# Conditioning products moved from attention into retention projections, with a weight place of their own

**Trace summary.** The page is one execution under the profiler, slowest core; times in us unless marked ns, Lnnn a source line. Parts: engine busy times, 40 slices in busy tenths (PEclk is TensorE's granted clock), DMA queues, the critical chain, the costliest instruction groups (busy, mean ns, idle before and its releaser), DMA issues.

```text
span 3556.4 us, 51564 instructions; the slowest of 8 cores (3521.7 to 3556.4 us)
## 1 busy us (share of the span) xinstructions
PE 3337.0 (94%) x19356; PEld 1719.1 (48%) x19697; DVE 1088.1 (31%) x2727; ACT 723.0 (20%) x1454; POOL 182.2 (5%) x346
## 2 busy tenths in 40 slices
PE   2599899989999998999999999999999999999998
PEld 2244566755665553444444444444444444444443
DVE  1255455226566653111111353110121011210113
ACT  3223566632222220000000132100010000000001
POOL 0000000000000000000000000000000000000000
PEclk9888999999999999999999999999999999999999
DMA  9852555435532348533322948998899998999975
GB/s 206 166 103 53 105 109 97 78 62 104 114 64 53 68 99 169 128 61 64 62 57 57 242 185 178 197 170 153 153 170 206 171 167 143 160 219 173 170 142 131
DMA packets 86802, 462.89 MB, mean 130 GB/s; under 512 B 11232, under 2 KB 28576, under 8 KB 35232
## 3 DMA queue, kind: packets, MB, share of 16 engines
q0 software_dynamic: 51168, 348.15, 57.0%
q1 hardware_dynamic: 35392, 111.43, 9.2%
HBM read 759.66 MB, written 48.01 MB: 227 GB/s over the span
## 4 chain that ended last, share of the span: by engine, by line
PE 86%; DMA 9%; DVE 2%; issue 2%; ACT 1%; DVEq 0%; SPq 0%; POOL 0%; ACTq 0%; POOLq 0%
PE pbk L1216 25%; PE pbk L1076 17%; PE pbk L1238 12%; PE pbk L1170 9%; PE pbk L993 6%; PE pbk L1068 4%; PE pbk L1195 4%; PE pbk L1051 2%; DMA sb_xsl<-x 2%; DMA sb_wsl<-w_mod 2%; PE pbk L1025 2%; DMA sb_wsl<-w_g 1%; DMA sb_wsl<-w_in 1%; DMA sb_wsl<-w_out 1%; PE pbk L1248 1%
## 5 line engine op out<-in xcount | busy, mean ns | idle before, releaser
L1216 PE MATMUL pbk<-sb_hT,sb_wsl 128*128 128x512 bf16 x4139 | 908.0, 379 | 6.8 <-DMA sb_wsl<-w_g 2.3
L1076 PE MATMUL pbk<-sb_hT,sb_wsl 128*128 128x512 bf16 x2998 | 678.6, 381 | 17.5 <-DVE sb_orS L1500 6.5
L1216 PEld LDWEIGHTS pbk<-sb_hT,sb_wsl 128*128 128x128 bf16 x4224 | 413.1, 98 | 500.4 <-issue 3.0
L1076 PEld LDWEIGHTS pbk<-sb_hT,sb_wsl 128*128 128x128 bf16 x3072 | 300.8, 98 | 363.2 <-issue 21.8
L1238 PE MATMUL pbk<-sb_wsl,sb_hid 128*128 128x512 bf16 x1897 | 416.3, 379 | 2.1
L1497 DVE TENSOR_TENSOR sb_hid<-pbk,sb_su 128x512 bf16<-128x512 f32 x132 | 91.1, 691 | 776.0 <-PE pbk L1216 776.0
L993 PE MATMUL pbk<-sb_wsl,sb_hT 128*128 128x512 bf16 x1106 | 301.4, 416 | 19.8 <-DVE sb_hT L1494 9.7
L1238 PEld LDWEIGHTS pbk<-sb_wsl,sb_hid 128*128 128x128 bf16 x1936 | 189.4, 98 | 228.4
L1265 ACT ACTIVATE sb_pT<-pbk 128x512 bf16<-128x512 f32 x416 | 230.4, 598 | 126.1 <-PE pbk L1025 97.6
L1265 ACT ACTIVATE sb_su<-pbk 128x512 bf16<-128x512 f32 x132 | 78.8, 597 | 787.2 <-PE pbk L1216 787.2
L1497 DVE TENSOR_TENSOR sb_tB<-pbk,sb_bcg 128x512 f32<-128x512 f32 x96 | 65.9, 687 | 427.0 <-PE pbk L1238 362.6
(11 more groups left out here) (155 smaller groups left out, 2346.6 us busy)
## 6 DMA issues: line engine op xcount, KB each, us to landing
sb_wsl<-w_g POOLq DMA_DIRECT2D x66, 1024.0 KB, 21.3
sb_wsl<-w_u POOLq DMA_DIRECT2D x66, 1024.0 KB, 21.0
sb_wsl<-w_d POOLq DMA_DIRECT2D x60, 1024.0 KB, 9.2
sb_wsl<-w_in POOLq DMA_DIRECT2D x57, 1024.0 KB, 9.8
sb_wsl<-w_mod POOLq DMA_DIRECT2D x48, 1024.0 KB, 10.8
sb_x<-x SPq DMA_DIRECT2D x12, 1024.0 KB, 6.9
x1s<-sb_x SPq DMA_DIRECT2D x12, 1024.0 KB, 4.8
sb_x<-x1s SPq DMA_DIRECT2D x12, 1024.0 KB, 36.9
```

What stands on the lines that cost most here:

```text
L1076: ins = mm(pbk[u.b][:], lhsT=wv(ld, 16, 256)[:, k, c0:c0 + 128], rhs=hT[:, k, b * 512:(b + 1) * 512], start=k == 0, stop=k == 15)
L1216: ins = mm(pbk[u.b][:], lhsT=wv(ld, 16, 256)[:, k, e * 128:(e + 1) * 128], rhs=hT[:, k, b * 512:(b + 1) * 512], start=k == 0, stop=k == 15)
```

**Old kernel.**

- time, median of 3: 3562.64 us
- profiled execution: 3557.62 us, span 3556.4 us
- TensorE busy: 3337.0 us, 94%
- ScalarE / VectorE busy: 20% / 31%
- attention, 400 to 742 us of the span: TensorE busy: 82.02 + 84.21 + 73.74 + 79.47 us of 342
- attention: ScalarE busy: 52.43 + 55.86 + 53.66 + 52.06 us
- retention, 742 to 1000 us: TensorE busy, clock, DMA share: 237.74 us of 258, 0.97, 0.47
- retention, 1000 to 1320 us: TensorE busy, clock, DMA share: 308.20 us of 320, 1.00, 0.31
- conditioning products (L984), busy in 742 to 1000 us: 8.31 us for 288 matmuls

**Computes.**

```python
mod = silu(c) @ w_mod + b_mod                 # 6 * 2048 columns: shift, scale, gate, for both norms
sh_a, sc_a, g_a, sh_f, sc_f, g_f = split(mod, 6)
h = rms_norm(x, norm_a) * (1 + sc_a) + sh_a
z = h @ w_in                                  # attention q k v | retention q k v gate | branch gates
o_a = block_attention(q_a, k_a, v_a)          # 16 heads, 4 kv heads
o_r = bidir_retention(q_r, k_r, v_r, ...)     # 8 heads, chunks of 128 tokens, keys scaled by decay
merged = sigmoid(gate_a) * (o_a @ w_ba) + sigmoid(gate_r) * (norm(o_r) * silu(g_r) @ w_br)
x = x + g_a * (merged @ w_out)
h = rms_norm(x, norm_f) * (1 + sc_f) + sh_f
x = x + g_f * ((silu(h @ w_g) * (h @ w_u)) @ w_d)
```

**Patch.** All 32 later conditioning products stand in the projections of retention heads one to five: seven, seven, six, six and six. They use a new place, number 15, at 115 KB, whose first load waits for the decay tables to be made. The gate weights of a head are asked for at its start, and the key and query weights a head ahead. The second `kz` transpose stands behind the first gate product. The rows of gates that are made of the products are made after head six's projections and sent out after head seven's.

```diff
-        ld = P.load("w_in", win_idx(5120 + 256 * h), s)
+        if ld is None:
+            ld = P.load("w_in", win_idx(5120 + 256 * h), s)
...
-            fill = proj_gen(qpairs[g + 1], range(NT), g + 1, [5, 6, 7], mods=(0, 1, 3, 5, 6, 8, 10), step=4)
+            fill = proj_gen(qpairs[g + 1], range(NT), g + 1, [5, 6, 7], step=4)
...
+    mod_after = {1: (("q", 0), ("q", 1), ("q", 2), ("g", 0), ("g", 2), ("g", 3), ("g", 5))}
+    for h in (2, 3, 4, 5):
+        mod_after[h] = (("q", 0), ("q", 1), ("v", 0), ("v", 5), ("v", 10), ("g", 2), ("g", 5))[0:7 if h < 3 else 6]
+
+    def mod_at(h, *where):
+        if where in mod_after.get(h, ()):
+            mod_step(P.pool(RB), 15)
+            yield 0.9
+
     def rproj_gen(h):
-        ld = P.load("w_in", win_idx(3072 + 256 * h))
+        if h == 0:
+            kq_load[0] = P.load("w_in", win_idx(3072))
+        if h >= 2:
+            v_load[h] = P.load("w_in", win_idx(5120 + 256 * h))
+        g_load[h] = P.load("w_in", win_idx(7168 + 256 * h))
+        if h + 1 < 8:
+            kq_load[h + 1] = P.load("w_in", win_idx(3072 + 256 * (h + 1)))
+        ld = kq_load[h]
         for nb in range(3):
...
             yield 3.46
+            for x in mod_at(h, "q", nb):
+                yield x
...
-        for c6 in range(2):
+        ld = g_load[h]
+        def kz(c6):
             u = P.pool(RB, 1, 1)
             P.kz[h, c6] = u
             P.add("kz", h, c6, u)
-            yield 0.4
...
+        kz(0)
+        yield 0.4
+        for i in range(6):
+            e, nb = i // 3, i % 3
+            u = P.pool(RB, 0, 1)
+            P.sg[h, e, nb] = u
+            P.add("rg", h, e, nb, ld, u)
+            P.read(ld, u)
+            yield 3.46
+            if i == 0:
+                kz(1)
+                yield 0.4
+            for x in mod_at(h, "g", i):
                 yield x
...
+        elif ld.s == 15:
+            pool.wait_ge(S.dc, 4)
```

More of the change, by code:

```diff
@@ L87, in __init__ @@
         self.last = [0] * 8
-        self.nload = [0] * 15
-        self.slot_reader = [None] * 15
+        self.nload = [0] * 16
+        self.slot_reader = [None] * 16
         self.nearly = 0
@@ L445, in make_plan, with v_gen @@
     P.vr = {}
-    def v_gen(h, s, banks, step):
-        ld = P.load("w_in", win_idx(5120 + 256 * h), s)
+    def v_gen(h, s, banks, step, ld=None):
+        if ld is None:
+            ld = P.load("w_in", win_idx(5120 + 256 * h), s)
         for t in range(NT):
@@ L469, in v01 @@
                 yield x
-            if len(modq):
-                mod_step(P.pool([5, 6, 7]), 4)
-                yield 0.8
     P.add("rtab")
@@ L483, in make_plan @@
         if g < 3:
-            fill = proj_gen(qpairs[g + 1], range(NT), g + 1, [5, 6, 7], mods=(0, 1, 3, 5, 6, 8, 10), step=4)
-            ft = 12 * 3.46 + 6 * 0.45 + 7 * 0.8 + 3.2
+            fill = proj_gen(qpairs[g + 1], range(NT), g + 1, [5, 6, 7], step=4)
+            ft = 12 * 3.46 + 6 * 0.45 + 3.2
             n = 88 if g == 0 else 104
@@ L488, in make_plan @@
         else:
-            weave(attn, 104 + 8, v01(), 2 * 20.9 + 1.6)
+            weave(attn, 104 + 8, v01(), 2 * 20.9)
         if g < 2:
@@ L508, in bo_bank @@
         return P.bank(i)
-    def rproj_gen(h):
-        ld = P.load("w_in", win_idx(3072 + 256 * h))
+    kq_load, v_load, g_load = {}, {}, {}
+    mod_after = {1: (("q", 0), ("q", 1), ("q", 2), ("g", 0), ("g", 2), ("g", 3), ("g", 5))}
[5 more added lines that the diff above has]
+            yield 0.9
+    def rproj_gen(h):
+        if h == 0:
[6 more added lines that the diff above has]
+        ld = kq_load[h]
         for nb in range(3):
@@ L521, in rproj_gen @@
             yield 3.46
+            for x in mod_at(h, "q", nb):
+                yield x
         if h == 0:
             P.add("build_dc")
-        for x in two_mods(h):
-            yield x
         if h >= 2:
-            for x in v_gen(h, None, RB, 16):
+            for t, x in enumerate(v_gen(h, None, RB, 16, v_load[h])):
                 yield x
-        for c6 in range(2):
+                for x in mod_at(h, "v", t):
+                    yield x
+        ld = g_load[h]
+        def kz(c6):
             u = P.pool(RB, 1, 1)
@@ L532, in rproj_gen @@
             P.add("kz", h, c6, u)
-            yield 0.4
-        if h == 2:
-            for x in two_mods(h):
-                yield x
[L537 to L552, removed]
+        kz(0)
[11 more added lines that the diff above has]
+            for x in mod_at(h, "g", i):
+                yield x
     def rproj_time(h):
-        return 12 * 3.46 + 0.8 + (20.9 if h >= 2 else 0.0)
+        return 12 * 3.46 + 0.8 + (20.9 if h >= 2 else 0.0) + 0.9 * len(mod_after.get(h, ()))
     held_last = []
@@ L640, in make_plan @@
         weave(chain_gen(h), CHAIN_W, rproj_gen(h + 1), rproj_time(h + 1))
-        if h == 1:
+        if h == 5:
             assert not modq
             P.add("mod_rows")
-        elif h == 2:
+        elif h == 6:
             P.grow = P.pool(RB)
@@ L2239, in build @@
     T.wsl = [at(f"wsl{i}", WS + 8 * KB * i, [128, 4096], BF16) for i in range(4)]
-    T.wsl += [r(f"wsl{4 + i}", kb, [128, 4096], BF16) for i, kb in enumerate((112, 43, 54, 74, 82, 108, 68, 16, 24, 0, 8))]
+    T.wsl += [r(f"wsl{4 + i}", kb, [128, 4096], BF16) for i, kb in enumerate((112, 43, 54, 74, 82, 108, 68, 16, 24, 0, 8, 115))]
     T.xsl = [r(f"xsl{i}", 8 * i, [128, D], F32) for i in range(4)] + [at(f"xslp{i}", WS + 8 * KB * (2 + i), [128, D], F32) for i in range(2)]
@@ L2314, in build @@
         S.full, S.vdone, S.adone = sems("psum_full", 8), sems("psum_read_dve", 8), sems("psum_read_act", 8)
-        S.w, S.slot_read = sems("weight_in", 15), sem("slot_read")
+        S.w, S.slot_read = sems("weight_in", 16), sem("slot_read")
         S.const, S.prep_act, S.prep_dve = sem("const_in"), sem("prep_act"), sem("prep_dve")
```

**Effect.** The edit cost 1.3% of the run time.

The changed kernel took 3584.61, 3608.94 and 3626.38 us; a fourth execution, of 3924.57 us, had one half of the chip at a lower clock and is left out. The ratio to the kernel before is 1.013, 95% interval 1.0087 to 1.0172: about 46 us slower. The profiled execution took 3584.61 us, its slowest core 3583.4 us.

A forecast was written before the change was run, and what follows sets the result against it. TensorE was taken to set the pace from attention to the end of retention. Moved products +3, transposes -14 and load waits +11 gave about zero, taken as -4 us because waits were likelier smaller: 3558 us, range 3543 to 3573 us.

The forecast's parts named there:

- 1 us in each of the four others, 11 us: Retention: TensorE's added waits for conditioning loads through one place, 7 us in head one, 1 us in each of heads two to five.
- the slower outcome that I thought unlikely, 3578 us: Retention: the single place stalls TensorE, some 30 us in all, and lowers the granted clock; any slower result had chance 0.18.
- I count only 18 us as won: Attention and the stage after: 23 products leave, about 21 us, but TensorE sometimes waits for exponentials, so 18 us won.
- One product takes about 0.9 us of TensorE wherever it stands: Attention and retention: each conditioning product costs the same, so 23 moved ones take about 21 us out and back in.
- my loss of 3 us: Moved products: about 21 us come back in retention against 18 us won in the early stages, about 3 us net loss.
- I count 14 us back: Key transposes in retention: a gate between the two covers bank waits of 2 us; 14 us saved of near 18.
- brings nothing: Weights of keys, values and gates asked for a head earlier: no gain, as no TensorE wait for them is among the longest.
- The outcome that I named as the strongest against mine: Retention: single place stalls every head-one product and each later head's first, some 30 us, lower clock, 3578 us; slower: 0.18.

**Why the prediction was wrong.**

I forecast 3558 us, no change, with a range to 3573; the kernel is slower by 1.3% (ratio 1.013, interval 1.0087 to 1.0172), about 46 us. The main cause is that TensorE stands waiting for the conditioning weights in retention, most of it where one head's projections end and the next head's begin (a seam). The changed trace has 52.6 to 60.3 us of such waits by core. With these loads left out and every product kept, retention fell from 618.5 to 551.9 us and the kernel to 0.9924 of the one before. With the loads all kept, but the first of each head asked for ahead of the next head's key and query weights and a second place to land in, retention took 564.4 us and the kernel 0.9956 of the time before.

- **The step that failed: "1 us in each of the four others, 11 us" of waits in all.** The cost of a load was mis-sized. For heads two to five I compared the distance between two products, 8 to 17 us, with a landing time of 10.1 us, a median of the kernel before. I even lowered the sum for it, since loads issued together share the queue. At a seam that sharing works the other way: values, gates, and the next head's keys and queries are issued within 12 us ahead of the conditioning load, and one queue issues all weight loads in order. At the first seam the four loads landed about 6 us apart, the conditioning load last, 22.84 us after its issue; the product was due about 7 us after the issue and waited 15.82 us. At the first two seams the load could not be asked for sooner, as the head's last conditioning product had only just freed the single place; at the last two it stood behind the key and query load, which waited 23.45 us for its own place. The four seams cost 47.06 us on core 0, against the 4 us of my sum. For head one I said 7 us and the trace has 9.96. The Trainium skill (DMA: Bandwidth & Descriptors, section "Two DMAs through the same engine are not ordered") says that within one queue of one DMA engine descriptors start in order. The trace shows the landing of whole loads, and agrees: issued at 802.26, 802.78, 811.11 and 813.74 us, they landed at 819.2, 825.1, 831.7 and 836.6.
- **Two causes, the order and the single place.** The load order alone won 28.3 us of retention, the second place alone 20.1 us, both together 54.1 of the 66.6 us that the loads cost, a little more than the two added. With the order alone the waits of 7.60 and 7.84 us at the last two seams were gone and the two of 15.8 us fell to 9.88 and 8.50, while second products of a head came to wait up to 3.4 us for the single place. With the second place alone the seams still cost 43.7 us on core 0, since the key and query load ahead, which waits, holds the conditioning load back however many places are free. With one place it is also the waiting conditioning load that holds back the values and gates behind it, so that four loads crowd at the seam. The Trainium skill (Trainium Kernel Development and Optimization, section "Best Practices") advises double buffering to overlap loads with compute. Here a second place did pay, 20.1 us alone and 25.8 us on top of the better order, but neither repair alone made the kernel faster than before.
- **The lower clock.** I had it only in the slower outcome that I thought unlikely, 3578 us. Between 750 and 850 us of core 0 the granted clock was 0.95 before, 0.84 in the changed kernel and 0.98 without the loads. Over the whole of retention on that core the loads cost 66.7 us: 55.4 us of standing, and 11.3 us by which the same matmuls kept TensorE busy longer, at a clock of 0.94 against 0.98.
- **"I count only 18 us as won" in attention: right in direction, half the size.** Attention became 36.3 us shorter. Left out of my sum were the waits of these products for their own loads through one place. With those loads left out of the kernel before, attention took 412.8 to 413.6 us on every core instead of 421 to 435: 13.8 us at the median. The trace of the kernel before showed 5.4 to 12.0 us of these waits by core. The products themselves were worth 22.4 us there.
- **"One product takes about 0.9 us of TensorE wherever it stands": right.** Moving 23 of them out of attention won 22.4 us there, 0.97 us each. In retention, without the loads, they added 21.3 us to TensorE's busy time on core 0, 0.93 us each. Retention as a whole grew by only 17.3 us at the median, but that difference also holds the other parts of the change and the nine conditioning loads that the kernel before has in retention. So no gain or loss of a few us from moving the pure work is shown, neither my loss of 3 us nor a gain.
- **"I count 14 us back" for the second transposes: nothing.** With that move alone the kernel took 1.0002 of the time before and retention the same 534.6 us. The waits for banks added up to 20.6 us where they had been 19.4; they only stand at other instructions. I had read a wait at a transpose as the transpose's fault; in both traces it is ended by ScalarE or VectorE, and moving a transpose made neither of them ready sooner.
- **Asking early for keys, queries, values and gates "brings nothing": probably worse than that.** No wait for such weights was there to be saved, as I said. But these three loads are what the conditioning load now stands behind. Only a part of that was tested: with the conditioning load ahead of the keys and queries retention was 28.3 us shorter. No run asks for all three late again.
- **The outcome that I named as the strongest against mine pointed at the right thing, at half its size:** the single place stalls TensorE in head one and at the first product of each later head, with 30 us of stalls, a lower clock and 3578 us. The stalls were 52.6 to 60.3 us, and the place was only a part of the reason. I had not written down the order of the loads around a seam, which the code gives.

In sum, by the runs: attention -22.4 us of products and -13.8 us of their loads; retention +66.6 us of loads and +17.3 us of products and all the rest, with 0 for the transposes moved alone. Together this is +47.7 us in the two stretches. The ratio says 46 us for the kernel, from runs that spread over 42 us, and the profiled executions grew by 36.6 us on the median core, as the rest of the program was about 10 us shorter for a reason that stays open. Open too is how the last 12.5 us of the loads' cost, which stay with both repairs, would go.

**What to carry to other kernels.**

A load's distance to its use is not the distance between two uses of its place: write down, for each load, what stands ahead of it in the issuing queue and what that waits for, above all where a stage changes and several loads become free at once. A second place does not free a load that stands behind a blocked one, and with one place a load waiting for it blocks those behind it: here each repair alone won 20 to 28 us and both together 54. A median landing time is no price for a load that is the last of several; here the fourth landed after 22.84 us, the median after 8.9. Before counting a wait as saved by moving an instruction, ask which engine frees the bank and whether that engine gets done any earlier.

**What was not expected of the hardware.**

The same kind of 1 MB load landed in 8.9 us at the median and in 22.84 us with up to 3 MB ahead of it, and four in flight landed about 6 us apart; between 801 and 838 us the DMA queues moved 5.27 MB, 142 GB/s, at some 84% of the 16 engines' time:

```profile
DMA packets 722, 5.27 MB, mean 142 GB/s; under 512 B 80, under 2 KB 80, under 8 KB 80
...
q0 software_dynamic: 720, 5.24, 84.0%
```

Attention before differed by 14 us from core to core (421.2 to 435.0 us), and by 0.8 us once the conditioning loads were gone from it (412.8 to 413.6 us): the spread between cores was theirs.
